# A hand-written order for the differential-attention stage, Hyena projections inside the unit stream, and another order of MLP column groups

**Profiler page.** How to read it: one execution, slowest core, us unless ns; L and a number is a source line. 1 busy time by engine, 2 the same in 40 slices (tenths; PEclk the granted TensorE clock), 3 DMA queues, 4 the chain that set the end, 5 groups by cost and what they waited for, 6 DMA issues and landing times.

```text
span 3596.1 us, 50687 instructions; the slowest of 8 cores (3568.8 to 3596.1 us)
## 1 busy us (share of the span) xinstructions
PE 3152.9 (88%) x18244; PEld 1493.3 (42%) x18244; DVE 1773.6 (49%) x3014; ACT 1285.2 (36%) x1954; POOL 305.6 (8%) x399
## 2 busy tenths in 40 slices
PE   8996687668999989989997688899997898989997
PEld 2432344443444433344443222344443554644443
DVE  5552554445444433445345654453354656575338
ACT  4443234563122525641123568640232112124030
POOL 0000000000000100000000000000001332410000
PEclk9998899889999999999998899999998999999999
DMA  8868231006563775455645231184632111226131
GB/s 208 147 129 159 52 59 24 13 1 99 90 94 62 144 118 88 86 92 94 92 73 99 36 48 24 14 133 66 107 73 61 42 31 35 61 46 117 24 60 70
DMA packets 246648, 276.19 MB, mean 77 GB/s; under 512 B 14850, under 2 KB 224291, under 8 KB 246404
## 3 DMA queue, kind: packets, MB, share of 16 engines
q0 software_dynamic: 183600, 195.47, 35.8%
q1 hardware_dynamic: 62804, 77.48, 7.5%
HBM read 437.91 MB, written 26.28 MB: 129 GB/s over the span
## 4 chain that ended last, share of the span: by engine, by line
PE 71%; DVE 9%; ACT 8%; issue 6%; DMA 5%; SPq 0%; DVEq 0%; POOL 0%; ACTq 0%; POOLq 0%
PE psall L778 19%; PE psall L794 18%; PE psall L581 4%; PE psall L1999 4%; ACT PT L2343 4%; PE psall L1351 3%; PE psall L1033 3%; PE psall L1374 3%; PE psall L2092 2%; PE psall L1986 2%; PE psall L2133 2%; PE psall L1014 2%; PE psall L2151 2%; DMA tab<-na_tab 1%; ACT hT L609 1%
## 5 line engine op out<-in xcount | busy, mean ns | idle before, releaser
L778 PE MATMUL psall<-hT,ring 128*128 128x512 bf16 x3072 | 672.9, 381 | 28.4 <-ACT hT L609 28.4
L794 PE MATMUL psall<-ring,uT 128*128 128x512 bf16 x3072 | 668.3, 379 | 0.1
L2343 ACT ACTIVATE PT<-psall 128x1024 bf16<-128x1024 f32 (+4 forms) x480 | 457.5, 1012 | 220.8 <-PE psall L2092 133.8
L830 ACT ACTIVATE r<-psall 128x512 f32<-128x512 f32 x384 | 229.4, 600 | 764.7 <-PE psall L778 637.8
L778 PEld LDWEIGHTS psall<-hT,ring 128*128 128x128 bf16 x3072 | 300.8, 98 | 392.3 <-issue 37.2
L794 PEld LDWEIGHTS psall<-ring,uT 128*128 128x128 bf16 x3072 | 298.6, 98 | 361.5 <-issue 4.5
L664 DVE TENSOR_TENSOR psall<-psall,gate_bc 128x512 f32<-128x512 f32 x288 | 195.3, 694 | 455.2 <-PE psall L794 384.0
L872 DVE TENSOR_TENSOR uT<-r 128x512 bf16<-128x512 f32 x352 | 238.8, 690 | 361.5 <-ACT r L830 361.5
L1999 PE MATMUL psall<-ring,hT 128*128 128x512 bf16 x1056 | 267.3, 406 | 34.9 <-DVE rtB L2493 18.2
L2092 PE MATMUL psall<-qT,kT 64*128 64x512 bf16 (+4 forms) x896 | 175.8, 389 | 31.3 <-ACT PT L2343 24.2
L1585 DVE TENSOR_TENSOR t<-psall,Ht 128x512 f32<-128x512 f32 x192 | 122.6, 685 | 107.5 <-PE psall L1351 77.6
(11 more groups left out here) (216 smaller groups left out, 3864.9 us busy)
## 6 DMA issues: line engine op xcount, KB each, us to landing
ring<-mlp_w POOLq DMA_DIRECT2D x64, 1024.0 KB, 11.4
ring<-ada_w POOLq DMA_DIRECT2D x36, 1024.0 KB, 11.7
ring<-da_w_qkv POOLq DMA_DIRECT2D x14, 1024.0 KB, 14.1
ring<-na_w_qkv POOLq DMA_DIRECT2D x14, 1024.0 KB, 14.2
ada_ring<-ada_w POOLq DMA_DIRECT2D x12, 1024.0 KB, 12.5
tab<-na_tab POOLq DMA_DIRECT2D x16, 768.0 KB, 8.3
Ht<-Hscr SPq DMA_DIRECT2D x96, 128.0 KB
Hscr<-hst SPq DMA_DIRECT2D x80, 128.0 KB
```

The lines of the kernel that those rows point to most:

```text
L778: m = pe.matmul(k.ps[:, b, :], lhsT=slot[:, kc, mb * 128:(mb + 1) * 128], rhs=k.hT[:, kc, tb * 512:(tb + 1) * 512], start=(kc == 0), stop= ...
L794: m = pe.matmul(k.ps[:, b, :], lhsT=k.uT[:, kq * 8 + kc, t * 128:(t + 1) * 128], rhs=slot[:, kc, :], start=(kq == 0 and kc == 0), stop=(kq ...
L830: act.activation(k.r32[:, r % 4, :], k.ps[:, b, :], AF.Relu).then_inc(*k.act_did.up("r", i, r))
L2343: act.activation(a.PT[:, pt_slot(run, n), :, 0:width], k.ps[:, p:p + 2, 0:width], AF.Exp, scale=0.125).then_inc(*k.act_did.up("P", i, run, n))
```

**Timings so far.**

| what | us |
| --- | --- |
| median of 3 runs (lowest to highest) | 3628.89 (3617.76 to 3993.29) |
| the profiled execution | 3597.09, span 3596.1 |
| all engines, busy: PE, VectorE, ScalarE, GpSimd | 3152.9, 1773.6, 1285.2, 305.6 |
| differential attention, 300 to 850 us: span, PE busy | 550.0, 388.8 |
| Hyena, 2687 to 3235 us: span, PE busy | 548.0, 469.1 |
| each MLP product (L778, L794), PE busy in all | 672.9, 668.3 |

**Computes.**

```python
# layer 0: differential attention, 1024 latent tokens against 1024 latent + 256 cached keys
ql, kl = rope_pair(ql), rope_pair(kl)
p1 = softmax_f32(q1 @ k1 * scale); p2 = softmax_f32(q2 @ k2 * scale)
o = (p1 - lam * p2).astype(v.dtype) @ v
out = (rms_norm(o, subln_g) * (1 - lam_init)).reshape(B, L, 1024) @ w_o
# layer 3: Hyena, the context and the latent tokens as separate sequences
parts = split(centred_short_conv(h @ w_in, short_w, short_b), 3)
z = parts[0]
for o in range(2):
    z = parts[o + 1] * (long_conv(z, freq_resp[:, o]) + z * filter_bias[o])
out = z @ w_o
# every layer
x = layer_norm(DN_ALPHA * x + gate * out, g, b)
x = layer_norm(DN_ALPHA * x + gate2 * (square(relu(modulate(x) @ w1)) @ w2), g2, b2)
```

**Modification.** The differential attention gets a plan of its own, with every projection, transpose and output product put at a stated piece of the core. Both halves of the context keys come first, both halves of the latent values come ahead of the latent core, and the loads of the rotary tables are issued at the first `AV`. In Hyena a projection is cut into `in` (PE), `mid` (ScalarE), `fin` (VectorE) and `end` (ScalarE), most projections become guests inside the blocks, two at a block's start and two in the middle and end, and the first outputs are taken before the last block ends. The MLP puts two column groups between the carried transposes and the third token block's group.

```diff
 def mlp_order(i, half):
-    order = [("u", 0, 0), ("u", 0, 1), ("tr",), ("u", 0, 2), ("u", 1, 0), ("u", 1, 1), ("u", 1, 2), ("ada", 0),
-             ("u", 2, 0), ...
+    if half == 0:
+        order = [("u", 0, 0), ("u", 0, 1), ("tr",), ("u", 1, 0), ("u", 1, 1), ("u", 0, 2), ("u", 1, 2), ("ada", 0)]
+    else:
+        order = [("u", 0, 0), ("u", 0, 1), ("u", 0, 2), ("u", 1, 0), ("u", 1, 1), ("u", 1, 2), ("ada", 0)]
...
-                    for t in ((4,), (6, 8), (10,))[c - 1]:
+                    for t in (((0, 4), (2, 6), (8, 10)) if i in (0, 3) else ((4,), (6, 8), (10,)))[c - 1]:
                         vec_affine(k, hs_in, (t, t + 1))
...
+UNITS = (("l", 0), ("l", 1), (0, 0), ("l", 2), (1, 0), ("l", 3), (0, 1), (1, 1), ("l", 4), ("l", 5), ("l", 6), ("l", 7))
+GUESTS = {
+    (0, 0): ((0, 0, (2,), "l"), (0, 0, (3,), "l"), (1, 0, (2,), "l"), (1, 0, (3,), "l")),
+    (0, 1): ((2, 0, (0, 1), "c"), (2, 0, (0,), "l"), (2, 0, (1,), "l"), (0, 1, (0, 1), "c")),
...
+    for n, (o, cb) in enumerate(HY_BLOCKS):
+        plan += [("I", o, cb, 0)] + guest(o, cb, 1, ("F", o, cb, 2))
+        for u in range(1, 9):
+            plan += [("F", o, cb, u + 2)]
...
+            plan += [("I", o, cb, u)]
+            if u == 7:
+                plan += [("E", o, cb, "c")]
...
+        if last:
+            plan += [("out", 0), ("og", 0)]
+        plan += guest(o, cb, 2) + [("F", o, cb, 11), ("I", o, cb, 9)]
+        if last:
+            plan += [("I", o, cb, 10), ("out", 1), ("og", 1), ("I", o, cb, 11), ("E", o, cb, "l")]
+        else:
+            plan += tokens(*after, 0) + tokens(*after, 1) + [("I", o, cb, 10)] + guest(o, cb, 3, *tokens(*after, 2))
+            plan += [("I", o, cb, 11), ("E", o, cb, "l"), ("F", *after, 0)] + guest(*after, 0) + [("F", *after, 1)]
...
+def da_latent_core(fill):
+    plan, issued = [], 0
+    for n in range(160):
+        s, at = n // 10, n % 10
+        while issued < 160 and issued <= n + 2:
+            plan.append(("S", "l", issued))
+            issued += 1
+        if at == 0:
+            plan += fill.get((s, -1), [])
+            if issued < 160:
+                plan.append(("S", "l", issued))
+                issued += 1
+        plan.append(("AV", "l", n))
+        if at == 9:
+            plan.append(("fin", "l", s))
+        elif s > 0 and at in (3, 4):
+            plan.append(("unit" if at == 3 else "oT", "l", s - 1))
+        if at < 9:
+            plan += fill.get((s, at), [])
+    return plan
+
+def da_plan():
...
+    plan = [("pf", "qc", c, 0) for c in range(4)]
+    plan += turned(pt("ck", 0, ctx) + pt("ck", 1, ctx)) + pt("cv", 0, ctx) + [("lam",)]
...
+    plan += pt("v", 1, lat) + turned(k1[:2])
+    fill = {}
+    for s in range(3):
+        a, b = k1[2 + 2 * s], k1[3 + 2 * s]
+        fill[s, -1], fill[s, 3], fill[s, 5], fill[s, 8] = [a], [turn(a)], [b], [turn(b)]
+    for m, a in enumerate(pt("q", 0, b2)):
+        fill[3 + m, -1], fill[3 + m, 3], fill[3 + m, 6] = [a], [turn(a)], [("tr", 1, 0, m)]
+    for m, a in enumerate(pt("q", 1, b2)):
+        fill[7 + m, -1], fill[7 + m, 3] = [a], [turn(a)]
+    places = ((8, 6), (9, 6), (10, 6), (11, -1), (11, 6), (12, -1), (12, 6), (13, -1))
+    for m, place in enumerate(places):
+        fill[place] = [("o", 4 + m // 2, m % 2)]
...
     for item in att_plan(kind, i):
+        if kind == "da" and item == ("AV", "c", 0):
+            sp_load(k, a.ropec[:], rope("ropec"), "darope", 0)
+            sp_load(k, a.ropes[:], rope("ropes"), "darope", 1)
```

More of the change, by code:

```diff
@@ L549, in sp_gate_rows, with sp_gate @@
         sp_store(k, k.d["gate"][i, gi, :, hf * 512:(hf + 1) * 512], k.grow[:, hf, :], "gate_row", i, gi, hf)
-def sp_gate(k, i, gi):
+def sp_gate(k, i, gi, groups=(0, 1)):
     sp = k.sp
@@ L558, in sp_gate @@
         sp.wait_ge(*k.vec_did.at("og", o_key(hs - 1), 11, 1))
-    for g in range(2):
+    for g in groups:
         sp_load(k, k.gate_bc[:, g, :], k.d["gate"][i, gi, g:g + 1, :].partition_broadcast(128), "gate", i, gi, g)
@@ L1251 @@
 HY_SLOTS = (0, 1)
-UNITS = (("l", 0), (0, 0), ("l", 1), (1, 0), ("l", 2), (0, 1), ("l", 3), (1, 1), ("l", 4), ("l", 5), ("l", 6), ("l", 7))
-def hy_plan():
[L1258 to L1283, removed]
-    return plan
@@ new lines, with steps, guest, tokens @@
+HY_BLOCKS = ((0, 0), (0, 1), (1, 0), (1, 1), (0, 2), (0, 3), (1, 2), (1, 3))
+GUESTS = {
[7 rows of a table added]
+}
+HY_SUMS = {(2, 0): (((0, 0), 0, 5),), (0, 1): (((0, 0), 5, 12), ((0, 1), 0, 3)),
+           (1, 1): (((0, 1), 3, 12), ((1, 0), 0, 12), ((1, 1), 0, 3)), (2, 1): (((1, 1), 3, 12), ((0, 2), 0, 3)),
+           ("o", 0): (((0, 2), 3, 12), ((0, 3), 0, 12), ((1, 2), 0, 3)), ("o", 1): (((1, 2), 3, 12), ((1, 3), 0, 3)),
+           "rest": (((1, 3), 3, 12),)}
+def hy_plan():
+    def steps(op, guest):
+        part, d, chs, side = guest
+        return [(op, part, d, ch, side) for ch in chs]
+    def guest(o, cb, n, *between):
+        if (o, cb) not in GUESTS:
+            return list(between)
+        g = GUESTS[o, cb][n]
+        return steps("in", g) + steps("mid", g) + list(between) + steps("fin", g) + steps("end", g)
+    def tokens(o, cb, g):
+        return [("zt", o, cb, g), ("ztok", o, cb, g)]
+    plan = [("in", 0, 0, ch, "c") for ch in range(4)] + [("in", 1, 0, ch, "c") for ch in range(2)]
+    plan += [("mid", 0, 0, ch, "c") for ch in range(4)] + [("fin", 0, 0, ch, "c") for ch in range(2)]
+    plan += [("tr", 0), ("tr", 1), ("tr", 2), ("tr", 3), ("hT", 0), ("hT", 1)]
+    plan += [("fin", 0, 0, ch, "c") for ch in (2, 3)] + [("end", 0, 0, ch, "c") for ch in range(4)]
+    plan += [("mid", 1, 0, 0, "c"), ("fin", 1, 0, 0, "c"), ("hT", 2), ("hT", 3), ("end", 1, 0, 0, "c"), ("mid", 1, 0, 1, "c"), ("fin", 1, 0, 1, "c"), ("end", 1, 0, 1, "c")]
+    plan += [("in", 1, 0, 2, "c"), ("mid", 1, 0, 2, "c"), ("in", 1, 0, 3, "c"), ("mid", 1, 0, 3, "c")]
+    plan += [("fin", 1, 0, 2, "c"), ("end", 1, 0, 2, "c"), ("fin", 1, 0, 3, "c"), ("end", 1, 0, 3, "c")]
+    for part, ch in ((0, 0), (0, 1), (1, 0), (1, 1)):
+        plan += [(op, part, 0, ch, "l") for op in ("in", "mid", "fin", "end")]
+    for g in range(3):
+        plan += tokens(0, 0, g)
+    plan += [("F", 0, 0, 0)] + guest(0, 0, 0) + [("F", 0, 0, 1)]
+    for n, (o, cb) in enumerate(HY_BLOCKS):
+        plan += [("I", o, cb, 0)] + guest(o, cb, 1, ("F", o, cb, 2))
+        for u in range(1, 9):
+            plan += [("F", o, cb, u + 2)]
+            if u == 8 and (o, cb) in GUESTS and n > 0 and n < 7:
+                plan += [("aff", 2 * n - 2), ("aff", 2 * n - 1)]
+            plan += [("I", o, cb, u)]
+            if u == 7:
+                plan += [("E", o, cb, "c")]
+        last = n == len(HY_BLOCKS) - 1
+        after = None if last else HY_BLOCKS[n + 1]
+        if last:
[6 more added lines that the diff above has]
+            plan += [("I", o, cb, 11), ("E", o, cb, "l"), ("F", *after, 0)] + guest(*after, 0) + [("F", *after, 1)]
+    return plan
@@ L1299, in pe_inproj, with hy_in_bank @@
+def hy_in_bank(part, d, ch, side):
+    early = {(0, 0, "c"): 4, (0, 1, "c"): 5, (0, 2, "c"): 0, (0, 3, "c"): 1, (1, 0, "c"): 6, (1, 1, "c"): 7, (1, 2, "c"): 0, (1, 3, "c"): 1,
+             (0, 0, "l"): 2, (0, 1, "l"): 4, (1, 0, "l"): 6, (1, 1, "l"): 0}
+    if d == 0 and (part, ch, side) in early:
+        return early[part, ch, side]
+    return 6 + ch % 2 if side == "c" else 6
 def pe_inproj(k, part, d, ch, side, w):
@@ L1302, in pe_inproj @@
     key = ("in", part, d, ch, side)
-    b0 = in_banks(k, part, d, ch, side)
+    b0 = hy_in_bank(part, d, ch, side)
+    for j in range(1 if side == "c" else 2):
+        k.banks.take((b0 + j,), *key, j)
     pe.wait_ge(*landed(k, w))
@@ L1403, in pe_hyena @@
                 k.pe_did.also("w", w[key])
-        elif op == "carry":
-            for cp in range(4):
-                pe_tr(k, hs_in, 2, cp, ALL8)
+        elif op == "tr":
+            pe_tr(k, hs_in, 2, item[1], (2 + item[1],))
         elif op == "zt":
@@ L1466, in act_inproj, with in_places @@
     act.wait_ge(*k.pe_did.at("in", part, d, ch, side))
[L1467 to L1470, removed]
+    for e in earlier:
+        act.wait_ge(*k.vec_did.at("vdone", e))
+        act.wait_ge(*k.act_did.at("vdone", e))
+    act.activation(h.v32[:, at:at + width], pp, AF.Identity, bias=h.sbc[:, fcg:fcg + 1],
                    scale=h.swc[:, 24 + fcg:24 + fcg + 1]).then_inc(*k.act_did.up("mid", s))
+def in_places():
+    last, turn, out = [None] * 4, 0, []
+    for item in hy_plan():
+        if item[0] != "mid":
+            continue
+        n = 1 if item[4] == "c" else 2
+        turn = turn + turn % 2 if n == 2 else turn
+        halves = [(turn + j) % 4 for j in range(n)]
+        out.append((halves[0] * 512, sorted({last[x] for x in halves if last[x] is not None})))
+        for x in halves:
+            last[x] = len(out) - 1
+        turn += n
+    return out
 def in_place_of(k, part, d, ch, side):
@@ L1517, in act_hyena @@
     act.wait_ge(*k.vec_did.at("og", o_key(hs_in), 11, 1))
```

(125 more changed lines are left out.)

86 lines of the change are left out of this document (36 added, 50 removed), and 5 rows, old and new, of the table GUESTS.

**Predicted.** TensorE was taken to bound all three places, with unchanged products, so only waits and slower clock could go. Attention 80, Hyena 35 and MLP 25 sum to 140 us; 115 kept, from about 3620 to 3505 us, range 3430 to 3585.

**Outcome.** The kernel now needs 3.7% less time.

The changed kernel takes 0.9625 of the time of the kernel before (95% interval 0.9567 to 0.9683).

The account below looks back on a forecast made before the run.

Parts of the forecast that it names:

- new waits: Whole kernel: packed plans make new waits, so 115 us of the summed 140 us were kept.
- 77 us of waits: Differential attention: TensorE's idle time falls by 25, 30, 12 and 10 us, 77 us together.
- first values: Differential attention: a pass's first values wait 35.7 us for VectorE to empty the previous pass's banks; 25 us go.
- The transposes of rotated tiles: Differential attention: transposes wait 34.0 us for their rotated tile; placed some pieces later, they lose 30 us of it.
- The wait behind the state stores: Differential attention: one wait of 21.9 us; moving the rotary loads behind the stores takes 12 us of it.
- Small waits: Differential attention: the smaller waits of TensorE give 10 us.
- the clock's term: Differential attention: fewer gaps bring the clock from about 0.87 to 0.92, shrinking 389 us of work by about 20.
- ScalarE begins to limit: Latent core: ScalarE, busy 125 us there, begins to limit, so the attention's gain is counted as 80 us in all.
- projections as guests between the units: Hyena: projections and forward transforms wait 16.1 and 41.1 us; with guests, 35 us of 79 idle should go.
- they overlap with the products: Hyena: projections as guests overlap with the products, the reason given for 35 us less idle time.
- The MLP: First MLP products wait 28.4 us for the carried block of hT; two column groups of 7 us each cover it: 25 us.
- The feared way to no gain: Guests and fills starve ScalarE's exponentials and queue VectorE's products behind convolution steps: 3580 us; within 2% had 0.17.

**Why the prediction was right, and where its steps were not.**

- **The total.** 3505 us was forecast in a range of 3430 to 3585, faster by over 2% at 0.80. The measured ratio is 0.9625, with 3475.56 us as the lowest time. Direction and size are right, but the parts are not split as forecast, and the sum came near partly by luck: of its 140 us the attention gave 13 more than its 80 (93, as the median over the cores), Hyena 28 less than its 35, and the MLPs 4 less than their 25. The 25 us held back for "new waits" of packed plans had no row behind them.
- **The main cause is the differential attention's new order of steps,** with its later loads. With that plan alone in the old kernel its stage takes 458.7 us, as in the whole change (458.4), where it took 551.3. On core 5 the stage lost 106.1 us of the kernel's 139. TensorE does the same products; its idle time fell from 162.6 to 81.3 us, and its busy time by 24.9 us, as the clock rose from 0.86 to 0.94.
- **Its terms.** Forecast were 77 us of waits, and on core 5 the idle time fell by 81.3 us, but not in the parts forecast. A pass is one of the 16 runs of the latent core over its keys, in 10 pieces of scores and values; its first values, waiting for VectorE to empty the banks of the pass before, were to give 25 us and gave 24.3 (35.7 to 11.4). The transposes of rotated tiles were to give 30 and gave 15.9 (34.0 to 18.1). The wait behind the state stores was to give 12 and gave 18.9 (21.9 to 3.0), less a new wait of 8.5 us for weights; on the other cores the new wait (13.5 to 17.8 us on cores 4, 6 and 7) was about as long as the old one (7.3 to 20.1 us), so there the term gave little or nothing. Small waits were to give 10 and gave the rest, about 31. The sum of 77 came out by luck; the clock's term, 20 us against 24.9, was well sized.
- **The failed step in that stage** is what came after them, that "ScalarE begins to limit" in the latent core, which cut 97 to 80 us. In the new latent core ScalarE is busy 172.0 of 232.4 us, and TensorE waits 5.4 us for exponentials in the stage, about as much as before (5.1). That the projections put between the pieces gave ScalarE this slack is a reading of the plan, not tested.
- **In the latent core both placements carry the gain:** the projection ahead of a pass's first values, and the transpose several steps behind its projection. With what stands ahead of the first values put behind them, the stage takes 495.2 us instead of 458.4; with the transposes one piece behind their projections, 511.4. More than a third of the first loss was clock, not waiting: in its latent core TensorE did the same 1,901 products in 211.4 us instead of 197.2. The Trainium skill, "TensorE: Matmul & The Clock Gate", Part 1, says that the throttled state is the default and that activity releases it. The traces agree with it: in the latent core the granted clock was 0.97 with 35 us of idle time, 0.91 with 59 and with 72 us, and 0.86, in the kernel before, with 87 us.
- **Hyena was mis-sized.** 35 us were forecast from projections as guests between the units (a unit is one forward transform, VectorE's products with a filter tile, and the inverse transform), and 6.6 us came (545.3 to 538.7). Even these are not shown to come from the new Hyena order: in the old kernel with the new attention plan alone, Hyena as it was takes 539.4 us. The step "they overlap with the products" was half right: projections stopped waiting (16.1 to 4.2 us). But the products needed filter tiles sooner than two buffers could bring them; VectorE waited 42.5 us for these loads, where it had been 17.1, and TensorE 40.5 us for the products, where it had been 12.1. With four buffers the stage takes 504.7 us; with four buffers and the old order it takes 540.1. So with buffers enough the new order is worth 35 us, and the filter loads took it. On core 5, between these last two, TensorE's idle time fell by 27 us and its busy time by 14 us, with the clock at 0.98 instead of 0.92; the forecast gave the clock nothing, for it took the 0.94 of one window for the stage, which was at 0.91. The forecast named no load at all. The Trainium skill, "Trainium Kernel Development and Optimization", Best Practices, advises to double-buffer for performance; here two buffers were too few, and the measurement decides.
- **The MLP** was forecast at 25 us. It gives 37.3 when its new order is put into the old kernel alone (9.3, 9.7, 8.3 and 10.0 us): the four waits for the transposed block, 28.4 us together, are gone, and the clock in those stretches is 1.00 in three and 0.98 in the last, where it was 0.99 and 0.97. In the change 21.3 us are left (2.1, 1.8, 7.2 and 10.2). The sum had no term for this: the PSUM banks that take TensorE's products are handed out by a count that runs on through the program, the new attention plan takes 34 more of them than the old one, so the later attentions end on other banks, and the MLPs' first products wait for VectorE to free them. With the count put back by two, 11.1 us of such waits fall to 1.5, and the two stretches by 5.4 and 5.3 us.
- **The feared way to no gain**, guests and fills starving the exponentials and the products, came true only for the products, through loads and not through VectorE's queue, and only in Hyena.
- **Left open:** the part of the attention stage up to the end of its context core (the attention of the context tokens) gave 29 us of the 93 (143.0 to 113.6 us, medians over the cores), and no run takes it apart; how the wait behind the state stores divides between the later rotary loads and the order of the projections is part of that. Which part of Hyena's new order (the guests' places or the context units close together) asks for the filters sooner was not tried either.

**What to carry to other kernels.**

Put work that depends on nothing ahead of the step that waits for another engine to empty its banks, and place a tile's consumer several steps behind its producer: the first was worth 37 us here and the second 53 us, each with some 14 us of it from TensorE's clock, which fell from 0.97 to 0.91 when the gaps came back. When an order gets denser, recount for every stream that feeds it how far ahead its loads are issued; here loads that had been mostly hidden became the next limit. A bank or buffer turn that runs on through the program carries a change of one stage into the next ones, so look at the first product of each stage behind the change.

**What the runs showed that had not been expected.**

A single gap of some 4 us ahead of a long row of products also made the products behind it slower. The timeline of PE in the changed kernel, at the first products of MLP 0, MLP 1 and MLP 3 (start, length, count, and the idle time before):

```profile
733.38 13.98 PE L782 MATMUL psall<-hT,ring 128*128 128x512 bf16 x64
...
1451.31 15.66 PE L782 MATMUL psall<-hT,ring 128*128 128x512 bf16 x64 [4.08 <-DVE x L678]
...
3105.44 13.97 PE L782 MATMUL psall<-hT,ring 128*128 128x512 bf16 x64 [1.54 <-DVE x L678]
```

The same 64 products take 13.98 us with no gap and 13.97 us behind one of 1.54 us, but 15.66 us behind one of 4.08 us: the granted clock averaged 0.64 over the first 4.7 us, so the first of them ran at the lower of its two levels, 1.2 and 2.4 GHz, and 1.00 over the next 4 us. The wait of 4.08 us thus cost 5.8 us. Between the two lengths it can go either way: behind a gap of 2.76 us, in the same kernel, 64 products of the attention's output took 13.97 us on core 5 and 15.55 us on core 7.

The second is how early a filter tile must be asked for. On the chain of work that ended last in the changed kernel, in a Hyena block, one 128 KB load of a filter tile stands from its issue with

```profile
2682.95 6.64 DMA Ht<-Hscr
```

while VectorE's four products of the two context units ahead of it took 2.47 us. The other filter loads on that chain stand with 2.2 to 6.8 us. Two tiles ahead are less than most of these loads take.
